# gMLP projection contracted in two halves over five open accumulators, with modulation blocks 0 and 2 loaded first

## The chip, the cores and the metric

The kernel runs on one core of a Trainium2 chip. The metric is the device time of one execution, in microseconds; lower is better. PE is the matrix engine, DVE the vector engine, ACT the scalar engine, POOL the general one; SP only issues DMAs. All data are 32-bit floats.

## The reference, cut to what matters

One step of a diffusion backbone: 128 context tokens and 512 latent tokens, 1024 channels. The change concerns the first part of it:

```python
sh1, sc1, gt1, sh2, sc2, gt2 = jnp.split(mod, 6, axis=-1)    # mod = silu(c) @ ada_w + ada_b
h = _rmsnorm(x, lp['norm1_g']) * (1 + sc1) + sh1
p = h @ lp['w_in']
pa, pb, pc = jnp.split(p, [COLS_A, COLS_A + COLS_B], axis=-1)
...
u, vg = jnp.split(jax.nn.gelu(pb), 2, axis=-1)
```

Context tokens take their modulation from `c_ctx`, latent tokens from `c`. `pb`, 512 columns, feeds the gMLP branch; `pc` feeds the convolution branch, `pa` the scan. Behind them follow the scans, an output projection, a grouped mixture of experts and a last norm.

## The kernel before, in words

Every engine has its own program, written out in the order in which it runs; semaphores named by strings join them (`up` counts one up, `at` gives the value to wait for). Tokens are handled in five tiles `t` of 128, tile 0 being the context. Channels are handled in eight blocks `k` of 128.

**Parameters.** ACT issues 13 small DMAs that fill the rows of `prow` and `crow`: `c_ctx` and `c` first, `conv_w` last (L2205, L2217). PE waits for all 13, turns both to columns (L2352, L2353), DVE copies them to `pcol`, and ACT makes `silu_c` (L2221).

**Norm.** `x_rms` (ACT, L2228) sums squares of a token tile and makes `rstd`; `xnorm` (DVE, L2286) scales the tile; `xn_T` (PE, L2369) turns it in two halves of four blocks.

**Modulation.** `ada_w` comes in 12 blocks of 512 columns, 2 MiB each. Blocks 0 and 1 are the shift of this norm, blocks 2 and 3 its scale; blocks 0 and 2 belong to channels 0 to 511, blocks 1 and 3 to the rest. `ada_mm` (PE, L265 the bias, L271 the 32 products, shown as 64 instructions) makes a block, `ada_row` (DVE, L237) copies it, `ada_cols` (PE, L278) turns it. After all four, DVE makes `modT` and `gain` (L2293, L2296).

**gMLP projection** (`proj` chunk 4). ACT (L211, `h1_act`, blocks 0 to 3) and DVE (L2303, blocks 4 to 7) scale and shift the turned tile into `h1T`; PE multiplies its eight blocks with the weights (L2391) into bank 2 or 3; ACT applies gelu (L2235). The next tile is turned behind these matmuls.

**Ring.** `RING` lists the order in which `ada` and `proj` weight blocks share four slots of 2 MiB. SP loads in that order (`ring_load`) and waits before each load until the slot's former block was last used; a wait holds up everything behind it on SP. `xin` holds two token tiles, so `x_load` 2 to 4 wait for an earlier tile's norm.

**Tiles after it.** `tile_mm` (L694 context, L695 latent) makes 19 more blocks of 128 columns; the convolution's four (chunk 5) come first. Their results are all that the convolution on DVE (from L2329) and the later stages wait for. Later `ada_mm` calls stand between the tiles (`BEFORE_TILE`).

```python
                    for t in range(NT):
                        pe.wait_ge(*at("h1T_act", (t, 0)))
                        pe.wait_ge(*at("h1T_dve", (t, 1)))
...
                        if t + 1 < NT:
                            xn_T(t + 1)
```

## Time and profile before

| | |
|---|---|
| median of 3 runs | 872.54 us (872.40 to 872.63) |
| the profiled execution | 872.2 us; its span 870.4 us |
| PE busy over the span | 744.4 us (86%) |
| DVE, ACT, POOL busy | 479.5, 265.3, 50.7 us |
| first PE instruction | at 13.71 us |
| gMLP projection on PE | from 34.20 us, next stage from 79.13 us |

The span is what the profiler sees between the first and the last instruction; the 1.8 us beside it are outside. A PE instruction of 32-bit floats shows as two in a trace (x16 for eight matmuls). Busy time of PE contains modelled ends, so lengths are best read from one start to the next.

### The profile page before, as it was taken

What the parts mean: (1) busy time and instruction counts of PE and PEld (TensorE: products, weight loads), DVE (VectorE), ACT (ScalarE), POOL (GpSimd) and SP (SyncE); (2) the same over time, 40 slices, a digit from 0 to 9 for tenths busy, and PEclk for the clock granted to TensorE, in tenths of its full rate; (3) what the DMA queues carried; (4) which work ended last, traced back from release to release, by engine and by line L of the source; (5) the groups of instructions that cost most, each with busy time, mean ns of one, the idle gap of its engine ahead of it and who ended that gap; (6) DMA issues with size and microseconds to landing.
All of it is one profiled execution on the core that took longest, in us unless ns stands there. A gap on an engine that the chain in (4) does not pass through costs nothing. (4 is left out here: it accounts for less than half of the span.)

```text
span 870.4 us, 18538 instructions
## 1 busy us (share of the span) xinstructions
PE 744.4 (86%) x7710; PEld 450.8 (52%) x7710; DVE 479.5 (55%) x1066; ACT 265.3 (30%) x570; POOL 50.7 (6%) x89
## 2 busy tenths in 40 slices
PE   1889999999999768988989897999935999999960
PEld 1544555656556357777777786445533433333320
DVE  0221069975259987897999776353463233233322
ACT  1251112323464383575563452111210000000003
POOL 4000000000000000000000000100001022221120
PEclk9999999899999876978989999899955999999995
DMA  9893052216212000000000009721128999999957
GB/s 340 313 292 111 1 194 105 90 51 241 99 48 114 25 2 30 2 3 5 4 9 2 10 3 352 243 101 49 49 97 335 428 314 350 363 372 365 278 142 266
DMA packets 41037, 134.89 MB, mean 155 GB/s; under 512 B 6239, under 2 KB 8806, under 8 KB 36582
## 3 DMA queue, kind: packets, MB, share of 16 engines
q1 hardware_dynamic: 36676, 118.89, 36.7%
q0 software_dynamic: 4032, 14.68, 6.9%
q8 instruction: 64, 1.05, 0.5%
q14 instruction: 23, 0.19, 0.1%
q10 hardware_dynamic: 242, 0.08, 0.0%
HBM read 116.83 MB, written 17.33 MB: 154 GB/s over the span
## 5 line engine op out<-in xcount | busy, mean ns | idle before, releaser
L695 PE MATMUL banks<-arena 128*128 128x512 f32 x304 | 156.6, 597 | 0.0
L2054 PE MATMUL banks<-arena 128*64 128x512 f32 x448 | 101.1, 605 | 2.5 <-ACT arena L1626 0.8
L694 PEld LDWEIGHTS banks<-arena 128*128 128x128 f32 x304 | 56.9, 192 | 69.4 <-issue 69.2
L2054 PEld LDWEIGHTS banks<-arena 128*64 128x64 f32 x448 | 34.0, 140 | 66.7 <-issue 64.8
L694 PE MATMUL banks<-arena 128*128 128x128 f32 x304 | 60.7, 281 | 0.0
L1913 DVE TENSOR_TENSOR arena<-arena,banks 128x256 f32<-128x256 f32 x14 | 5.9, 422 | 89.4 <-ACT arena L1632 89.4
L552 DVE SCALAR_TENSOR_TENSOR arena<-arena 128x640 f32<-128x640 f32 x60 | 48.7, 881 | 0.0
L1632 ACT ACTIVATE arena<-banks 128x256 f32<-128x256 f32 x14 | 5.4, 383 | 140.1 <-PE banks L2054 140.1
L695 PEld LDWEIGHTS banks<-arena 128*128 128x128 f32 x304 | 46.6, 194 | 0.0
L2391 PE MATMUL banks<-arena 128*128 128x512 f32 x80 | 35.5, 597 | 7.8 <-ACT arena L211 6.2
L981 DVE TENSOR_TENSOR arena<-arena 128x30 f32<-128x30 f32 (+14 forms) x120 | 39.9, 332 | 4.1
L1973 PE MATMUL banks<-arena,catBC 128*128 128x512 f32 x80 | 37.9, 631 | 4.9 <-issue 4.9
L978 DVE TENSOR_TENSOR arena<-arena 128x30 f32<-128x30 f32 (+14 forms) x120 | 39.3, 327 | 2.5
L1973 PE MATMUL banks<-arena,rkvT 128*128 128x512 f32 x80 | 35.3, 594 | 0.0
L1009 DVE TENSOR_TENSOR arena<-banks,causal_mask 128x512 f32<-128x512 f32 x40 | 25.7, 683 | 13.7 <-PE banks L1116 12.7
L1928 DVE SCALAR_TENSOR_TENSOR arena<-banks,loraT,arena 128x512 f32<-128x512 f32 x28 | 19.7, 747 | 24.2 <-PE banks L2080 20.8
L2080 PE MATMUL banks<-catBC,arena 128*64 128x512 f32 x64 | 29.2, 598 | 1.6 <-DVEq L1415 1.6
L564 DVE TENSOR_TENSOR arena<-arena 128x641 f32<-128x641 f32 x15 | 12.4, 824 | 32.2 <-ACT arena L644 32.2
L1565 POOL DMA_INDIRECT sum_rows<-arena,loraT x14 | 22.0, 1568 | 132.8 <-DMA sum_rows<-arena,loraT 75.6
L2080 PE MATMUL banks<-rkvT,arena 128*64 128x512 f32 x64 | 29.2, 599 | 0.0
L641 ACT ACTIVATE arena<-banks 128x128 f32<-128x128 f32 x15 | 4.2, 278 | 81.3 <-PE banks L695 81.3
L1973 PEld LDWEIGHTS banks<-arena,catBC 128*128 128x128 f32 x80 | 15.9, 204 | 23.9 <-issue 23.8
(369 smaller groups left out, 1410.1 us busy)
## 6 DMA issues: line engine op xcount, KB each, us to landing
arena<-in_moe_w_gu_dram SPq DMA_DIRECT2D x16, 2048.0 KB, 13.1
arena<-in_ada_w_dram SPq DMA_DIRECT2D x11, 2048.0 KB, 9.4
arena<-in_w_in_dram SPq DMA_DIRECT2D x5, 2048.0 KB, 10.2
arena<-in_moe_w_down_dram SPq DMA_DIRECT2D x8, 1024.0 KB, 9.2
arena<-modulations SPq DMA_DIRECT2D x8, 512.0 KB, 9.2
catBC<-in_moe_w_down_dram SPq DMA_DIRECT2D x4, 1024.0 KB, 5.6
rkvT<-in_moe_w_down_dram SPq DMA_DIRECT2D x4, 1024.0 KB, 9.1
sum_rows<-arena SPq DMA_DIRECT2D x5, 512.0 KB, 2.6
```

Source lines behind the costliest of these rows:

```text
L552: v.scalar_tensor_tensor(dst, src, ccol[:, 2 * k + c:2 * k + c + 1], dst, ALU.mult, ALU.add) \
L694: T_.matmul(ctx_[:, 0:P], w, h1T[:, k, 0:P], start=(k == 0), stop=(k == KD - 1))
L695: x = T_.matmul(lat[:, :], w, h1T[:, k, P:T], start=(k == 0), stop=(k == KD - 1))
L978: v.tensor_tensor(t, vsub[:, j + 1:32, j:j + 1].to_broadcast([P, n, j]), vsub[:, j:j + 1, 0:j].to_broadcast([P, n, j]), ALU.mult).then_inc ...
L981: v.tensor_tensor(vsub[:, j + 1:32, 0:j], vsub[:, j + 1:32, 0:j], t, ALU.add).then_inc(*up("inverse_step", ("sub_add", m, j)))
L1009: v.tensor_tensor(dst, t[:, :, :, w, :], gmask[:, w, :, :, :].rearrange("p i d n -> p (i d) n").unsqueeze(1).to_broadcast([P, 2, 4, 64]), ...
L1565: g.indirect_dma_start(sum_dram, bass.IndirectOffsetOnAxis(ap=sum_u[:, i:i + 1], axis=0), yrow[:, i % 2, :], None, compute_op=ALU.add).the ...
L1928: v.scalar_tensor_tensor(yrow[:, i % 2, cs], ps[5 + hf][:, :], slot_gate[:, i:i + 1], gate_row[:, i % 2, cs], ALU.mult, ALU.mult) \
L1973: x = T_.matmul(ps[6 + hf][:, :], lhs, wout[:, i, hf * 512:(hf + 1) * 512], start=(i == 0), stop=(i == KD - 1))
L2054: x = T_.matmul(ps[2 + s][rows, :], hT[:, s, c, rows], wgu[buffer_of(i, l)][:, c, :], start=(c == 0), stop=(c == KD - 1))
L2080: x = T_.matmul(ps[5 + hf][rows, :], actT[:, s, c * P:(c + 1) * P][:, rows], wdn[buffer_of(i, l)][:, c, hf * 512:(hf + 1) * 512], start=(c ...
L2391: x = T_.matmul(ps[2 + t % 2][:, :], h1T[:, k, t * P:(t + 1) * P], wslot(n)[:, k, :], start=(k == 0), stop=(k == KD - 1))
```

## The change

What was done in one piece for all eight channel blocks is done in two halves.

- **Condition vectors alone.** `c_ctx` and `c` have their own semaphore `cond_landed`, stand in rows 0 to 15 of `prow`, and are turned by themselves (L2414); `silu_c` reads them where PE left them. The other parameters are turned later, behind the first `ada_mm`.
- **Order of loads.** Blocks 0 and 2 of `ada_w` come first, then blocks 0 to 3 of the projection's weights (1 MiB), token tiles 1 to 3, block 1, token tile 4, block 3, and the other half of the weights. Token tiles 2 and 3 land in the still unused `gl`, so no load of them waits for a norm.
- **Five accumulators.** `proj_b(t, k0)` multiplies two channel blocks for tile `t` into bank 2 + t, which stays open. Blocks 0 to 3 of all tiles come first, with the turns of the next tile and blocks 1 and 3 of the modulation between them; blocks 4 to 7 of all tiles come after that.
- **Who scales.** Blocks 0 to 3 are scaled by DVE alone (`h1_dve`, L2334). ACT copies blocks 4 to 7 raw into `h1T` (`turned_rows`, L214); they are scaled in place at the end, for all tiles, two blocks by ACT (`late_h1_act`, L223) and two by DVE (`late_h1_dve`, L2341).
- **gelu** runs for all five tiles at the end; the first two tiles of the convolution wait for it (L711), as they reuse banks 4 to 7.
- The load behind the projection (`ada` 4, and `proj` 3 behind it on SP) now reuses the projection's slot and so waits for its end. Two semaphores are merged into others.

```diff
+        FIRST_MODS = [0, 2, 1, 3]
+        RING = [("ada", 0), ("ada", 2), ("proj", 4), ("ada", 1), ("ada", 3), ("proj", 5), ("ada", 4), ("proj", 3), ("ada", 5), ("proj", 1),
...
+        xbuf = [xin[:, 0, :], xin[:, 1, :]] + [gl[:, 2 * i:2 * i + 2, :].rearrange("p t n -> p (t n)") for i in range(2)] + [xin[:, 0, :]]
+        def x_sem(t):
+            return f"x_landed{(0, 1, 0, 2, 0)[t]}"
+
...
+        def turned_rows(act, t):
+
+            act.wait_ge(*at("xn_T", (t, 1)))
+            nc.scalar.copy(h1T[:, 4:8, t * P:(t + 1) * P], ps[1][:, :].rearrange("p (k q) -> p k q", k=4)).then_inc(*up("h1T_act", ("raw", t)))
...
+        def late_h1_act(act, gi):
+
+            act.wait_ge(*at("gain1", 1))
+            act.wait_ge(*at("mod1", 1))
+            act.wait_ge(*at("h1T_act", ("raw", NT - 1)))
+            for k in range(4, 6):
+                cols = h1T[:, k, LATE_COLS[gi]]
+                nc.scalar.activation(cols, cols, ACT.Identity, bias=modT[:, SH1, k, gi:gi + 1], scale=gain[:, 0, k, gi:gi + 1]) \
+                    .then_inc(*up("h1T_act", ("late", gi)))
...
             n = RING.index(("proj", c))
             if k == 0:
                 pe.wait_ge(*at(f"ring_landed{slot(n)}", n))
+                if i < 2:
+                    pe.wait_ge(*at("gelu", 3 + i))
...
+                elif j == 4:
+                    src = A["w_in"][0].rearrange("(k p) n -> p k n", p=P)[:, :, C0[j]:C0[j] + CW[j]]
+                    if half:
+                        sp.wait_ge(*at(f"ring_landed{slot(n)}", (n, 0)))
+                    ks = slice(4 * half, 4 * half + 4)
+                    sp.dma_start(wslot(n)[:, ks, :], src[:, ks, :]).then_inc(*up16(f"ring_landed{slot(n)}", (n, half)))
...
             x_load(0)
+            sp.dma_start(adab, A["ada_b"][0].rearrange("(j g q) -> g j q", j=12, g=4)).then_inc(*up16("ada_b_landed"))
             ring_load(0)
-            sp.dma_start(adab, A["ada_b"][0].rearrange("(j g q) -> g j q", j=12, g=4)).then_inc(*up16("ada_b_landed"))
-            for n in range(1, 5):
-                ring_load(n)
+            ring_load(1)
+            ring_load(2)
             x_load(1)
             x_load(2)
+            x_load(3)
+            ring_load(3)
+            x_load(4)
+            ring_load(4)
+            ring_load(2, half=1)
             sp.dma_start(wsrow, A["gmlp_ws"][0].rearrange("g p q -> p g q")).then_inc(*up16("ws_landed"))
-            x_load(3)
-            x_load(4)
             for n in range(5, len(RING)):
...
+                act.dma_start(prow[s:s + n, :], ap).then_inc(*up16("cond_landed" if name in ("c", "c_ctx") else "params_landed"))
...
-            act.wait_ge(*at("pcol"))
+            act.wait_ge(*at("param_T", "conditions"))
             for gi, n in enumerate(("c_ctx", "c")):
                 s, w = PR[n]
-                a.activation(silu_c[:, :, gi], pcol[:, s:s + w], ACT.Silu).then_inc(*up("silu_c"))
+                a.activation(silu_c[:, :, gi], ps[0][:, s:s + w], ACT.Silu).then_inc(*up("silu_c"))
...
             x_rms(0)
-            h1_act(act, 0)
+            turned_rows(act, 0)
             x_rms(1)
             x_rms(2)
-            h1_act(act, 1)
-            gelu(0)
+            turned_rows(act, 1)
             x_rms(3)
-            h1_act(act, 2)
+            turned_rows(act, 2)
             x_rms(4)
-            gelu(1)
-            h1_act(act, 3)
-            gelu(2)
-            h1_act(act, 4)
-            gelu(3)
+            turned_rows(act, 3)
+            turned_rows(act, 4)
+            late_h1_act(act, 0)
+            late_h1_act(act, 1)
+            act.wait_ge(*at("xn", 3))
+            for t in range(4):
+                gelu(t)
             act.wait_ge(*at("param_T", "spatial"))
             gelu(4)
...
+            def mod_cols(half):
+                dve.wait_ge(*at("mod_row_used", FIRST_MODS[2 * half + 1]))
+                mt = ps[0][:, 0:2 * P].rearrange("p (w k c) -> p w k c", w=2, k=4)[:, :, :, 0:2]
+                ks = slice(4 * half, 4 * half + 4)
+                v.tensor_copy(modT[:, 0:2, ks, :], mt).then_inc(*up("mod1", half))
...
+            def h1_dve(t):
+                gi = min(t, 1)
+                dve.wait_ge(*at("xn_T", (t, 0)))
+                for k in range(4):
+                    v.tensor_scalar(h1T[:, k, t * P:(t + 1) * P], ps[7][:, k * P:(k + 1) * P],
+                                    gain[:, 0, k, gi:gi + 1], modT[:, SH1, k, gi:gi + 1], ALU.mult, ALU.add) \
+                        .then_inc(*up("h1T_dve", (t, 0)))
...
+            def late_h1_dve(gi):
+                for k in range(6, 8):
+                    cols = h1T[:, k, LATE_COLS[gi]]
+                    v.tensor_scalar(cols, cols, gain[:, 0, k, gi:gi + 1], modT[:, SH1, k, gi:gi + 1], ALU.mult, ALU.add) \
+                        .then_inc(*up("h1T_dve", ("late", gi)))
...
+            ada_row(dve, 2)
+            mod_cols(0)
+            h1_dve(0)
+            xnorm(1)
+            h1_dve(1)
+            xnorm(2)
+            h1_dve(2)
+            xnorm(3)
+            ada_row(dve, 1)
+            h1_dve(3)
+            xnorm(4)
+            h1_dve(4)
+            ada_row(dve, 3)
+            mod_cols(1)
+            dve.wait_ge(*at("h1T_act", ("raw", NT - 1)))
+            late_h1_dve(0)
+            late_h1_dve(1)
+            dve.wait_ge(*at("param_T", "spatial"))
+            v.tensor_copy(wsT.rearrange("p g q -> p (g q)"), ps[1][:, :]).then_inc(*up("wsT"))
...
-            pe.wait_ge(*at("params_landed"))
+            pe.wait_ge(*at("cond_landed"))
             pe.wait_ge(*at("ident", 0))
-            T_.transpose(ps[0][:, 0:NPR], prow, ident[0:NPR, 0:NPR])
-            T_.transpose(ps[0][:, 128:128 + 2 * CONV_K], crow, ident[0:2 * CONV_K, 0:2 * CONV_K]).then_inc(*up("param_T", "vectors"))
+            T_.transpose(ps[0][:, 0:16], prow[0:16, :], ident[0:16, 0:16]).then_inc(*up("param_T", "conditions"))
...
+            def vectors_T():
+                pe.wait_ge(*at("params_landed"))
+                T_.transpose(ps[6][:, 0:NPR], prow, ident[0:NPR, 0:NPR])
+                T_.transpose(ps[6][:, 128:128 + 2 * CONV_K], crow, ident[0:2 * CONV_K, 0:2 * CONV_K]).then_inc(*up("param_T", "vectors"))
...
-            def xn_T(t):
+            def xn_T(t, hf):
                 pe.wait_ge(*at("xn", t))
-                for hf in range(2):
-                    n = 2 * t + hf
-                    if n >= 4:
-                        q = ((n - 4) // 2, (n - 4) % 2)
-                        pe.wait_ge(*at("h1T_dve" if hf else "h1T_act", q))
-                    for i in range(4):
-                        x = T_.transpose(ps[4 + n % 4][:, i * P:(i + 1) * P], xn[:, t % 2, (4 * hf + i) * P:(4 * hf + i + 1) * P],
-                                         ident[:, :])
-                    x.then_inc(*up("xn_T", (t, hf)))
...
+                if t and hf:
+                    pe.wait_ge(*at("h1T_act", ("raw", t - 1)))
+                elif t:
+                    pe.wait_ge(*at("h1T_dve", (t - 1, 0)))
+                for i in range(4):
+                    x = T_.transpose(ps[1 if hf else 7][:, i * P:(i + 1) * P], xn[:, t % 2, (4 * hf + i) * P:(4 * hf + i + 1) * P],
+                                     ident[:, :])
+                x.then_inc(*up("xn_T", (t, hf)))
...
+            def proj_b(t, k0):
+                half, gi = k0 // 4, min(t, 1)
+                pe.wait_ge(*at(f"ring_landed{slot(NB)}", (NB, half)))
+                if half:
+                    pe.wait_ge(*at("h1T_act", ("late", gi)))
+                pe.wait_ge(*at("h1T_dve", ("late", gi) if half else (t, 0)))
+                if t == 4 and k0 == 0:
+                    pe.wait_ge(*at("pcol"))
+                for k in range(k0, k0 + 2):
+                    x = T_.matmul(ps[2 + t][:, :], h1T[:, k, t * P:(t + 1) * P], wslot(NB)[:, k, :], start=(k == 0), stop=(k == KD - 1))
+                if k0 == KD - 2:
+                    x.then_inc(*up("proj_B", t))
+
+            xn_T(0, 0)
+            xn_T(0, 1)
             pe.wait_ge(*at("silu_c"))
-            for j in range(4):
-                ada_mm(pe, j)
-                if j:
-                    ada_cols(pe, j - 1)
+            ada_mm(pe, 0)
+            vectors_T()
+            ada_cols(pe, 0)
+            ada_mm(pe, 2)
+            ada_cols(pe, 2)
+            proj_b(0, 0)
+            xn_T(1, 0)
+            proj_b(0, 2)
+            xn_T(1, 1)
+            proj_b(1, 0)
+            xn_T(2, 0)
+            proj_b(1, 2)
+            xn_T(2, 1)
+            proj_b(2, 0)
+            xn_T(3, 0)
+            proj_b(2, 2)
+            ada_mm(pe, 1)
+            ada_cols(pe, 1)
+            xn_T(3, 1)
+            proj_b(3, 0)
+            xn_T(4, 0)
+            proj_b(3, 2)
+            xn_T(4, 1)
+            ada_mm(pe, 3)
+            proj_b(4, 0)
             ada_cols(pe, 3)
+            proj_b(4, 2)
+            ws_T()
+            for t in range(NT):
+                proj_b(t, 4)
+                proj_b(t, 6)
```

The opening of PE's program (banks are PSUM; L2352, L2353 turn the parameters, L2369 the first token tile, L265 and L271 make a modulation block). Before:

```order
L2352 MATMUL banks<-ident,arena 128x89
L2353 MATMUL banks<-ident,arena 128x62
L2369 MATMUL banks<-ident,arena 128x128 x8
L265 MATMUL banks<-arena 128x128
L271 MATMUL banks<-arena 2x128 x32
L265 MATMUL banks<-arena 128x128
L271 MATMUL banks<-arena 2x128 x32
L278 MATMUL banks<-ident,arena 128x128
```

Now L2414 turns the condition vectors, L2435 the token tile, L287 and L293 make a modulation block, L303 turns it, L2418 and L2419 turn the other parameters, L2450 is the projection:

```order
L2414 MATMUL banks<-ident,arena 128x16
L2435 MATMUL banks<-ident,arena 128x128 x8
L287 MATMUL banks<-arena 128x128
L293 MATMUL banks<-arena 2x128 x32
L2418 MATMUL banks<-ident,arena 128x89
L2419 MATMUL banks<-ident,arena 128x62
L303 MATMUL banks<-ident,arena 128x128
L287 MATMUL banks<-arena 128x128
L293 MATMUL banks<-arena 2x128 x32
L303 MATMUL banks<-ident,arena 128x128
L2450 MATMUL banks<-arena 128x512 x2
```

The turn of the many parameters moved behind the first modulation block, and the projection begins after two blocks in place of four.

The middle of PE's program, where block 3 of the modulation (L287, L293, L303) stands now; L2425 turns the gMLP's spatial matrices, and the twenty matmuls behind it are channel blocks 4 to 7 of all tiles:

```order
L2450 MATMUL banks<-arena 128x512 x2
L2435 MATMUL banks<-ident,arena 128x128 x4
L287 MATMUL banks<-arena 128x128
L293 MATMUL banks<-arena 2x128 x32
L2450 MATMUL banks<-arena 128x512 x2
L303 MATMUL banks<-ident,arena 128x128
L2450 MATMUL banks<-arena 128x512 x2
L2425 MATMUL banks<-ident,arena 128x128 x4
L2450 MATMUL banks<-arena 128x512 x20
```

Before, L2391 was eight matmuls in a row for each tile, with eight turns (L2369) between, and nothing of the modulation:

```order
L2391 MATMUL banks<-arena 128x512 x8
L2369 MATMUL banks<-ident,arena 128x128 x8
L2391 MATMUL banks<-arena 128x512 x8
L2369 MATMUL banks<-ident,arena 128x128 x8
L2358 MATMUL banks<-ident,arena 128x128 x4
L2391 MATMUL banks<-arena 128x512 x8
```

The turns and two modulation blocks now split the first half of the matmuls into pairs, and the second half runs in one piece.

SP's loads, before (`in_w_in` are projection weights, `in_ada_w` modulation weights, `in_x_sample` the latent token tiles):

```order
L2108 DMA arena<-in_x_prompt_dram 128x1024
L2127 DMA arena<-in_ada_w_dram 128x8x512
L2138 DMA arena<-in_ada_b_dram 4x12x128
L2127 DMA arena<-in_ada_w_dram 128x8x512 x2
L2124 DMA arena<-in_ada_w_dram 128x4x512
L2125 DMA arena<-in_ada_w_dram 128x4x512
L2130 DMA arena<-in_w_in_dram 128x8x512
L2108 DMA arena<-in_x_sample_dram 128x1024 x2
L2143 DMA arena<-in_gmlp_ws_dram 128x4x128
L2108 DMA arena<-in_x_sample_dram 128x1024 x2
```

and now:

```order
L2138 DMA arena<-in_x_prompt_dram 128x1024
L2173 DMA arena<-in_ada_b_dram 4x12x128
L2157 DMA arena<-in_ada_w_dram 128x8x512 x2
L2163 DMA arena<-in_w_in_dram 128x4x512
L2138 DMA arena<-in_x_sample_dram 128x1024 x3
L2157 DMA arena<-in_ada_w_dram 128x8x512
L2138 DMA arena<-in_x_sample_dram 128x1024
L2154 DMA arena<-in_ada_w_dram 128x4x512
L2155 DMA arena<-in_ada_w_dram 128x4x512
L2163 DMA arena<-in_w_in_dram 128x4x512
L2184 DMA arena<-in_gmlp_ws_dram 128x4x128
```

Half a block of projection weights and three token tiles moved ahead of the third modulation block.

## Rows read from the trace of the kernel before

**Rows 1.** PE in order of time, 13 to 80 us: start, length, engine, line.

```profile
13.71 0.41 PE L2352 MATMUL banks<-ident,arena 89*128 89x89 f32 x1 [13.71 <-DMA arena<-in_conv_w_dram]
...
18.66 1.97 PE L2369 MATMUL banks<-ident,arena 128*128 128x128 f32 x8 [4.25 <-DVE arena L2286]
20.57 0.79 PE L265 MATMUL banks<-arena 4*128 4x128 f32 x2
21.29 2.69 PE L271 MATMUL banks<-arena 128*2 128x128 f32 x64
...
28.98 0.48 PE L265 MATMUL banks<-arena 4*128 4x128 f32 x2
29.39 1.93 PE L271 MATMUL banks<-arena 128*2 128x128 f32 x64
...
31.73 0.33 PE L278 MATMUL banks<-ident,arena 128*128 128x128 f32 x1 [0.15 <-DVE arena L237]
34.20 7.11 PE L2391 MATMUL banks<-arena 128*128 128x512 f32 x16 [2.14 <-ACT arena L211]
41.15 1.04 PE L2369 MATMUL banks<-ident,arena 128*128 128x128 f32 x8
...
79.13 0.38 PE L694 MATMUL banks<-arena 128*128 128x128 f32 x2
```

**Rows 2.** Groups by line, 34.2 to 79.2 us, PE and its weight loads (PEld).

```profile
L2391 PE MATMUL banks<-arena 128*128 128x512 f32 x80 | 35.5, 597 | 7.8 <-ACT arena L211 6.2 <-DVE arena L2303 1.5
L2369 PE MATMUL banks<-ident,arena 128*128 128x128 f32 x32 | 4.1, 273 | 0.0
...
L2391 PEld LDWEIGHTS banks<-arena 128*128 128x128 f32 x80 | 14.8, 190 | 25.5 <-issue 19.0 <-ACT arena L211 6.5
```

**Rows 3.** PE's longest wait from 79 to 290 us: total, times, longest.

```profile
PE banks L2425 <- DVE arena L250: 1.6, 1, 1.6
```

**Rows 4.** DVE in order of time, opening.

```profile
6.04 0.30 DVE L2270 COPY ident<-arena 128x128 f32<-128x128 f32 x1 [4.78 <-POOL arena L2178]
...
31.39 0.29 DVE L237 COPY arena<-banks 128x128 f32<-128x128 f32 x1 [2.24 <-PE banks L271]
32.10 0.19 DVE L2293 COPY mod_cols<-banks 128x32 f32<-128x32 f32 x1 [0.42 <-PE banks L278]
32.32 0.24 DVE L2296 SCALAR_TENSOR_TENSOR gain_cols<-mod_cols,param_cols 128x8 f32<-128x8 f32 x2
32.60 1.36 DVE L2303 TENSOR_SCALAR arena<-banks,gain_cols,mod_cols 128x128 f32<-128x128 f32 x4
36.12 0.75 DVE L2286 TENSOR_SCALAR arena<-arena,rstd 128x1024 f32<-128x1024 f32 x1 [2.15 <-ACT rstd L2231]
```

**Rows 5.** ACT in order of time, opening.

```profile
14.87 0.31 ACT L2221 ACTIVATE arena<-param_cols 128x8 f32<-128x8 f32 x2 [7.85 <-DVE arena L2274]
...
34.61 1.06 ACT L2228 ACTIVATE arena<-arena 128x1024 f32<-128x1024 f32 x1 [0.50 <-DMA arena<-in_x_sample_dram]
```

**Rows 6.** Transfers issued in 0 to 20 us: count, KB each, us to landing.

```profile
arena<-in_ada_w_dram SPq DMA_DIRECT2D x3, 2048.0 KB, 14.5
...
arena<-in_x_prompt_dram SPq DMA_DIRECT2D x1, 512.0 KB, 3.4
```

**Rows 7.** The same view for 1.2 to 1.7 us: the first weight load alone.

```profile
arena<-in_ada_w_dram SPq DMA_DIRECT2D x1, 2048.0 KB, 9.4
```

**Rows 8.** Stages: busy time of PE, PEld, DVE, ACT, POOL; granted clock, DMA.

```profile
34.20:79.20 45.00, 39.37 (x117) 19.22 (x118) 10.70 (x36) 17.46 (x35) 0.00 (x0) 1.00 0.62 193
...
166.30:173.10 6.80, 6.80 (x67) 5.75 (x70) 6.80 (x11) 0.00 (x0) 0.00 (x0) 0.50 0.00 0
```

**Rows 9.** PE in order of time, 160 to 176 us.

```profile
163.68 6.46 PE L2425 MATMUL banks<-arena 128*128 128x64 f32 x40 [1.57 <-DVE arena L250]
...
170.79 3.03 PE L271 MATMUL banks<-arena 128*2 128x128 f32 x64
```

**Rows 10.** Groups by line, 0 to 130 us: the first conv work on DVE.

```profile
L2329 DVE TENSOR_TENSOR arena<-arena 128x640 f32<-128x640 f32 x2 | 1.6, 825 | 41.1 <-ACT arena L631 41.1
```

More of the change, by code:

```diff
@@ L167, in build @@
         C0 = {c: c * 512 if c < 4 else COLS_A + (c - 4) * 512 for c in range(6)}
-        RING = [("ada", j) for j in range(4)] + [("proj", 4), ("proj", 5), ("ada", 4), ("proj", 3), ("ada", 5), ("proj", 1),
+        FIRST_MODS = [0, 2, 1, 3]
+        RING = [("ada", 0), ("ada", 2), ("proj", 4), ("ada", 1), ("ada", 3), ("proj", 5), ("ada", 4), ("proj", 3), ("ada", 5), ("proj", 1),
                                                  ("ada", 6), ("ada", 7), ("proj", 0), ("ada", 8), ("ada", 9), ("proj", 2),
@@ new lines, in mod_cols @@
+            def mod_cols(half):
[3 more added lines that the diff above has]
+                v.tensor_copy(modT[:, 0:2, ks, :], mt).then_inc(*up("mod1", half))
+                dve.wait_ge(*at("mod1", half))
+                o = PR["norm1"][0] + 4 * half
+                for gi in range(2):
+                    v.scalar_tensor_tensor(gain[:, 0, ks, gi], modT[:, SC1, ks, gi], 1.0, pcol[:, o:o + 4], ALU.add, ALU.mult) \
+                        .then_inc(*up("gain1", half))
+                dve.wait_ge(*at("gain1", half))
```

133 lines of the change are left out of this document (50 added, 83 removed).

## The prediction

> **What bounds the kernel now.** I read PE in order of time first, since PE is busy 86% of the span, and looked at what ends its gaps. The opening has three [rows 1]. PE does nothing until 13.71 us, when the last of 13 parameter loads (`conv_w`) is in. It then waits 4.25 us for the first normed token tile, because `silu_c` stands ahead of that norm on ACT and starts at 14.87 [rows 5]. Then come four modulation blocks, a chain through DVE [rows 4], and the projection starts at 34.20. Its stage lasts until 79.13, when the first tile of the next stage starts. PE's work in it is 35.5 us of projection and 4.1 us of token turns, with 7.8 us of waits for ACT and DVE, since each tile is turned, scaled and multiplied one after the other [rows 2].
>
> What follows 79.13 hangs on this stage. The first convolution work on DVE sat idle 41.1 us until an ACT copy of a PE tile [rows 10], and PE's longest wait from 79 to 290 us is 1.6 us, for DVE [rows 3]. Nothing there is released by a clock or an early load. So I count when the first tile starts, and take the rest as moved with it.
>
> **The opening after the change.** PE needs `c_ctx`, `c` and the identity. The identity copy ends at 6.34 [rows 4]. The landing of the two vectors has no row. They are issued first on ACT's queue; the 512 KB token tile issued beside them landed after 3.4 us [rows 6], the last parameter was in at 13.71. That bounds their effect: nothing, if they are in by 6.34, and 7.4 us at worst. I take the identity as the limit, since `c` is 4 KB and leaves beside the tile, and keep the other end.
>
> - Turning the vectors takes 0.41 us [rows 1], so `silu_c` starts near 6.8 where it started at 14.87 [rows 5]: 8.07 us earlier. The norm of tile 0 follows unchanged, so its turn starts at 18.66 - 8.07 = 10.6 and modulation block 0 (bias at 20.57, products at 21.29 before) at 13.2 [rows 1]. Its weights are in: issued at 1.3, landed after 9.4 [rows 7].
> - It ends near 16.0. The other parameters' two turns stand behind it (their loads were in at 13.71); at 0.41 us each and 0.33 us for turning block 0, block 2 starts near 17.1 with its bias (0.4 us) and ends at 19.4 (1.93 us of products [rows 1]). Its weights now stand where the second load stood, at 2.3 + 14.5 = 16.8 [rows 6]: no wait, with half a microsecond to spare.
> - The chain behind it is that of before: the last products ended at 31.32, then a copy, a turn, `modT`, `gain` and four scalings [rows 4], and PE started at 34.20. ACT no longer scales beside DVE, and DVE's four scalings ended at 33.96. So I take 2.75 us, and the projection starts at **22.1**, 12.1 us earlier. Its weights' first half is 1 MiB behind 16.8; the first two loads landed 6.1 us apart (10.7 and 16.8), so it is in at 19.9.
>
> **The projection stage.** The work on PE up to the first tile:
>
> - 35.5 us of projection [rows 2]: the same 40 matmuls.
> - Turns of token tiles 1 to 4, 4.1 us [rows 2], and the four of the spatial matrices, half a tile's 1.04 us [rows 1]: 4.6 us.
> - Modulation blocks 1 and 3, moved here: each 0.48 us of bias, 1.93 us of products and 0.33 us of turn [rows 1], so 2 x 2.74 = 5.5 us.
> - One new wait. After block 1, DVE copies the row (0.29 us) while PE has nothing else, then PE turns it and half of tile 3 (0.85 us) while DVE scales tile 3 (1.36 us [rows 4]) behind that copy. PE waits 0.4 + 0.6 = 1.0 us.
> - The stage is cut into some 18 pieces. Where no wait stands at a change of work in the trace before, the next start is early by a modelled overlap (34.20 + 7.11 is past 41.15 [rows 1]), so a change costs nothing that shows. From above I bound it by a weight load that is not covered, 0.19 us [rows 2], which makes 3.4 us. I take 0.5 us, close to the row that shows nothing.
>
> Together 47.1 us: the first tile starts at 22.1 + 47.1 = **69.2**, where it started at 79.13.
>
> What I cost at nothing, with its cover: the old waits, 7.8 us [rows 2], vanish because the next tile's turn, scaling and norm run beside two pairs of matmuls (0.89 us a matmul, 7.11 over eight; 1.78 us a pair). A scaling (1.36 us) fits under one pair and half a turn (2.3 us); without the cover each tile loses 1.4 us. The late scalings wait for block 3: `modT` and `gain` (0.4 us), then two small blocks on each of DVE and ACT, 0.34 us each on DVE (1.36 over four [rows 4]) and on ACT at most twice that: 1.8 us, under one pair and the spatial turns (2.3 us). The 512-wide ones follow under the first tile's second half (3.6 us). Transfers, at 6.1 us for 2 MiB: token tile 1 is in at 21.4. Before, its norm ended 2.3 us after ACT took it up (34.61 to 36.12 and 0.75 [rows 4, 5]), so it is normed at 23.7, needed at 23.9: the least slack of all. Modulation blocks 1 (30.5, needed at 35) and 3 (38, needed at 44) and token tile 4 (32) have more, the second half of the weights (41, needed at 51) most. On SP, `ada` 4 and `proj` 3 move behind the end of the projection, at 69; together with `ada` 5 they are 5.5 MiB, 17 us, and the first is wanted after four tiles (eight times 640 columns each, at 0.89 us per 512), 35 us later.
>
> **The sum.** 79.13 - 69.2 = 9.9 us. Against the profiled execution of 872.2 us (span 870.4) that is 862.3; its time lies 0.3 us under the median of the runs, so against that I forecast 872.5 - 9.9 = **862.6 us**.
>
> **The clock of PE.** At 18.66 eight turns took 1.97 us, and from 41.15 on 1.04; the first modulation block 2.69 us, later ones 1.93 [rows 1]. The granted clock was 1.00, the 2.4 GHz level, throughout 34 to 79, with 7.8 us of waits in it; between 166.3 and 173.1 it was 0.50, after an idle 1.57 us and forty narrow matmuls, and came back during a modulation block [rows 8, 9]. So I expect the slow opening to end with block 0, as it did before, and the stage behind 22.1 to stay at the upper level. The Trainium skill, "TensorE: Matmul & The Clock Gate", section "A second HAM failure mode: psum-queue depth-cycling", speaks against this change: work that cycles through PSUM banks leaves PE idle in so many small gaps that the clock falls and rises again and again. The old stage, with a gap in every tile, does not bear that out; by the rule the time would go the way of the third rival.
>
> **The rivals.**
>
> 1. *The clock drops once.* PE idles from 19.4 to 22.1 but for one turn, or block 0 does not lift the clock. Then a stretch of 3 to 7 us (as long as that of 166.3 to 173.1, or half of it) runs at the 1.2 GHz level and loses half its length: 1.5 to 3.5 us, so 864.1 to 866.1 us. For it: the gap is a little longer than the 2.14 us at 34.20, with less around it. Chance 0.18.
> 2. *A load is late*: the condition vectors beyond 6.3, or token tile 1 beyond 21.6. Each microsecond costs one, up to the bound of 7.4: 863 to 870 us. Against it: the tile beside them landed at 4.2. Chance 0.08.
> 3. *Slower: the clock keeps toggling in the interleaved stage.* Every microsecond of work at the lower level costs one more. From 9.9 us of such work on, a fifth of the stage, the kernel is slower than before; half of the stage would make it 886 us. Against it: PE has fewer and shorter gaps than in the old stage, which kept 1.00 [rows 8]. Chance 0.03.
> 4. *The gain is swallowed later*, at a wait that does not move with the first tile: 870 to 872.5 us. Against it stand the waits of rows 3 and 10. Chance 0.04.
>
> **How the numbers follow.** The forecast, 860.5 to 864, has 0.67 (its low end: pieces cost nothing, the new wait is covered, and the later clock falls a little better). The range 860.0 to 866.5 adds the first rival and the near part of the second. A measurement here tells 0.2%, 1.7 us, from no change. Slower is the third rival and a little of any late load: 0.04; the fourth gives most of the same: 0.03; faster 0.93.
>
> **What would show it.** Right: PE's first turn near 6.4, the projection's first matmul near 22, no wait over 0.7 us between it and the first tile, that tile (L721) near 69, and every later stage about 10 us earlier. Wrong: a PE wait for a load in the opening, pairs of matmuls at 3.6 us in place of 1.78, a granted clock of 0.50 before 69, or a first tile at 69 with an end that did not move.

## The result, and the profile after

| | before | after |
|---|---|---|
| first comparison, median of 4 runs each | 872.59 us (872.40 to 875.48) | **858.64 us** (858.12 to 863.61) |
| ratio, 95% interval | | 0.9839 [0.9804, 0.9873] |
| all runs of the two unaltered kernels beside each other, here and below | 57 runs, median 873.02, mean 873.4 (867.32 to 879.71) | 16 runs, median 861.50, mean 861.7 (858.12 to 868.65) |
| profiled execution; its span | 872.2; 870.4 us | 858.79; 857.1 us |
| mean granted clock over that span | 0.921 | 0.931 |
| PE busy | 744.4 us | 738.0 us |
| projection starts; first tile | 34.20; 79.13 us | 23.94; 70.42 us |

The change is faster, by 14 us in the first comparison and by 11.7 us between the means of all runs. The forecast was 862.6 us with a range of 860.0 to 866.5. The recorded 858.64 lies below that range, and a single kernel's runs spread over more than 10 us, which the few runs shown ahead of the prediction did not tell.

PE in order of time, changed kernel, opening and projection stage (start, length, engine, line):

```profile
6.48 0.26 PE L2414 MATMUL banks<-ident,arena 16*128 16x16 f32 x1 [6.48 <-DVE half_ones L2311]
11.77 1.97 PE L2435 MATMUL banks<-ident,arena 128*128 128x128 f32 x8 [5.03 <-DVE arena L2316]
...
14.39 3.59 PE L293 MATMUL banks<-arena 128*2 128x128 f32 x64
...
19.23 1.93 PE L293 MATMUL banks<-arena 128*2 128x128 f32 x64
...
23.94 2.37 PE L2450 MATMUL banks<-arena 128*128 128x512 f32 x4 [2.04 <-DVE arena L2334]
26.10 1.06 PE L2435 MATMUL banks<-ident,arena 128*128 128x128 f32 x4
26.96 2.78 PE L2450 MATMUL banks<-arena 128*128 128x512 f32 x4
...
30.01 1.88 PE L2450 MATMUL banks<-arena 128*128 128x512 f32 x4
...
41.05 0.33 PE L303 MATMUL banks<-ident,arena 128*128 128x128 f32 x1 [0.42 <-DVE arena L258]
...
42.41 1.95 PE L2450 MATMUL banks<-arena 128*128 128x512 f32 x4 [0.60 <-DVE arena L2334]
...
53.25 17.33 PE L2450 MATMUL banks<-arena 128*128 128x512 f32 x40
70.42 0.38 PE L721 MATMUL banks<-arena 128*128 128x128 f32 x2
```

These answer to [rows 1]. PE's first turn comes 7.2 us earlier, the token turn 6.9, the projection 10.3, the first tile 8.7. The only waits inside the stage are the two of 0.42 and 0.60 us around modulation block 1. The first two pairs of matmuls take 2.37 and 2.78 us, later ones 1.88.

ACT in order of time, opening of the changed kernel (ACTq rows are its DMA issues):

```profile
4.24 1.56 ACTq L2244 DMA_DIRECT2D arena<-in_r_k_dram  x1
...
6.44 0.28 ACTq L2256 DMA_DIRECT2D arena<-in_conv_w_dram  x1
6.75 1.28 ACT L2260 ACT_TABLE_LOAD   x1 [6.75 <-issue]
8.04 0.25 ACT L2260 ACTIVATE arena<-banks 128x8 f32<-128x8 f32 x2
```

The condition vectors were turned by 6.74, but `silu_c` started at 8.04. ACT was busy issuing the 13 small loads until 6.72, since the issue of `r_k` took 1.56 us here and 0.33 before, and then loaded its function table, 1.28 us. In the kernel before, the same load lay hidden in the wait for the parameters, which [rows 5] passes over; ACT there:

```profile
5.74 1.28 ACT L2221 ACT_TABLE_LOAD   x1 [5.74 <-issue]
```

Stages of the changed kernel: busy time of PE, PEld, DVE, ACT, POOL; granted clock; DMA:

```profile
25.40:28.70 3.30, 3.30 (x9) 1.64 (x8) 1.50 (x5) 0.21 (x1) 0.00 (x0) 0.50 1.04 395
28.80:70.40 41.60, 40.58 (x241) 20.94 (x240) 10.56 (x40) 10.99 (x19) 0.00 (x0) 1.00 0.52 173
308.70:322.20 13.50, 6.84 (x233) 5.66 (x228) 8.93 (x14) 7.31 (x14) 0.00 (x0) 0.50 0.01 2
```

The clock dropped once, just behind the 2.04 us pause ahead of the projection, and stayed at the upper level for the rest of the stage.

**Where the 13.3 us between the two spans came from.** The first tile brings 8.7. The next 3.2 appear where [rows 9] stood. PE in the changed kernel, same place:

```profile
154.96 4.68 PE L2518 MATMUL banks<-arena 128*128 128x64 f32 x40 [1.56 <-DVE arena L271]
159.57 0.48 PE L287 MATMUL banks<-arena 4*128 4x128 f32 x2
159.98 1.93 PE L293 MATMUL banks<-arena 128*2 128x128 f32 x64
161.84 0.49 PE L721 MATMUL banks<-arena 128*128 128x128 f32 x2
```

The same pause (1.56 us, 1.57 before) and the same 40 narrow products, but at the 2.4 GHz level: 4.68 us in place of 6.46, and the block behind them 1.93 in place of 3.03. From here the lead is 11.9 us. The last 1.4 us come between 320 and 346 us. The clock reads 0.50 over 17.0 us there in the kernel before, with 3.4 us more from 343.8 on, and over 13.5 us in the changed one (308.7 to 322.2, above). Before:

```profile
319.90:336.90 17.00, 9.92 (x268) 8.51 (x262) 11.07 (x20) 7.47 (x14) 0.00 (x0) 0.50 0.02 5
```

From 346 us on the lead stays near 13.3 us. So 4.6 us of the 13.3 lie at places that the change does not touch. Two theories: **A**, where the low-clock stretches fall differs from one execution to the next, whatever the kernel, and the first comparison caught a lucky one; **B**, the changed kernel, by its content or by running 9 us earlier, removes the stretch at the spatial product for good.

### The profile page after: what moved, and what is told of

Same layout as the page of the kernel before. It is cut to its first block and busy times, and to the rows that moved or that the text cites. A ratio compares the mean times of both kernels' runs of the same rounds, so it can differ in the third digit from the quotient of the medians.

```text
span 857.1 us, 18558 instructions
## 1 busy us (share of the span) xinstructions
PE 738.0 (86%) x7711; PEld 444.9 (52%) x7711; DVE 480.9 (56%) x1073; ACT 260.8 (30%) x557; POOL 50.7 (6%) x89
## 5 line engine op out<-in xcount | busy, mean ns | idle before, releaser
L722 PE MATMUL banks<-arena 128*128 128x512 f32 x304 | 156.8, 598 | 0.0
L2450 PE MATMUL banks<-arena 128*128 128x512 f32 x80 | 37.7, 613 | 2.6 <-DVE arena L2334 2.6
L2391 DVE TENSOR_TENSOR arena<-arena 128x640 f32<-128x640 f32 x2 | 1.6, 824 | 50.3 <-ACT arena L656 50.3
## 6 DMA issues: line engine op xcount, KB each, us to landing
arena<-in_ada_w_dram SPq DMA_DIRECT2D x11, 2048.0 KB, 11.7
```

The costliest lines, as they stand in the source:

```text
L722: x = T_.matmul(lat[:, :], w, h1T[:, k, P:T], start=(k == 0), stop=(k == KD - 1))
L2450: x = T_.matmul(ps[2 + t][:, :], h1T[:, k, t * P:(t + 1) * P], wslot(NB)[:, k, :], start=(k == 0), stop=(k == KD - 1))
```

## The experiments

**The changed kernel again, unaltered.**

> The changed kernel once more, unaltered. In the profiles the first tile started 8.7 us earlier than before, but the end came 13.3 us earlier: 3.0 us were added where the clock was at 0.50 from 166 to 173 us in the kernel before and not in this one, 1.6 us where a low stretch near 320 us was shorter. Theory A (placement): whether a given pause lowers the clock depends on when it falls, so executions of one kernel may differ by whole low stretches: most near 858.5 us, some 3 to 5 us above, with a lower mean clock. Theory B (content): the change took the pauses away, so every execution is within 0.5 us of 858.5.

Measured: 861.71 us, median of 6 (859.72 to 863.38), ratio 0.9864 [0.9822, 0.9906]; before ran from 868.99 to 879.71 beside it. PE in its profile:

```profile
13.89 2.58 PE L293 MATMUL banks<-arena 128*2 128x128 f32 x64
...
18.52 1.93 PE L293 MATMUL banks<-arena 128*2 128x128 f32 x64 [0.89 <-DMA arena<-in_ada_w_dram]
...
23.22 1.95 PE L2450 MATMUL banks<-arena 128*128 128x512 f32 x4 [2.03 <-DVE arena L2334]
...
68.01 0.39 PE L721 MATMUL banks<-arena 128*128 128x128 f32 x2
...
152.57 6.40 PE L2518 MATMUL banks<-arena 128*128 128x64 f32 x40 [1.57 <-DVE arena L271]
```

And its stages:

```profile
23.20:68.00 44.80, 43.76 (x250) 22.72 (x251) 12.92 (x45) 13.06 (x25) 0.00 (x0) 1.00 0.64 214
155.30:162.00 6.70, 6.70 (x68) 5.65 (x71) 6.70 (x11) 0.00 (x0) 0.00 (x0) 0.50 0.00 0
```

The program is the same, but now the stage has no low stretch and the spatial product has one. That is A. It also shows the stage undisturbed: 44.8 us, with a first tile 11.1 us earlier than in the kernel before. From start to start, the projection's matmuls take 34.7 us of it, the turns 4.2, the two modulation blocks 4.9 and the two waits 1.0.

PE's 0.89 us wait is for block 2's weights. Their load, alone in the view, landed 16.4 us after its issue, at 18.48, where the second load of the kernel before needed 14.5 [rows 6]:

```profile
arena<-in_ada_w_dram SPq DMA_DIRECT2D x1, 2048.0 KB, 16.4
```

**Both kernels moved by less than a microsecond.** One unused product ahead of the first tile, in each:

```diff
+                    if i == 0:
+                        pe.wait_ge(*at("const", "all"))
+                        for _ in range(1):
+                            T_.matmul(ps[0][:, :], ident[:, :], below.rearrange("p a b -> p (a b)")[:, 0:512], start=True, stop=True)
```

> The kernel before, with one extra 128x512 matmul (0.87 us, its result unused) on PE just ahead of the first tile. Theory A (placement): the extra work only moves the stages; the low stretch at the spatial products may go, and then the kernel is about 2 us faster in spite of added work (872.5 + 0.9 - 3.0 = 870.4 us). Theory B (content): 872.5 + 0.9 = 873.4 us, with the low stretch from 167 to 174 us still there.

Measured: 876.15 us, median of 12 (871.89 to 883.82), ratio 1.0039 [1.0002, 1.0075]; first tile 0.8 us later, low stretch at the spatial product still there (166 to 176 us).

> The changed kernel with the same extra matmul ahead of the first tile. Theory B (content): 858.6 + 0.9 = 859.5 us. Theory A (placement): 859.5 us where no low stretch comes back, 862 to 864 us where the one at the spatial products (near 156 us) does.

Measured: 863.27 us, median of 6 (861.47 to 867.02), ratio 0.9883 [0.9839, 0.9926]. Its profile, of 864.1 us, has a low stretch at the start of the projection (23.5 to 26.9) and one at the spatial product (156.6 to 166.9). The shift moved both medians up by more than its 0.9 us, but by no more than the runs spread, so the times decide nothing. The changed kernel's profile speaks for A once more; that of the kernel before, where the stretch stayed, is what B expected too.

**The pause ahead of the projection filled.** Two unused 128x512 products stand in it:

```diff
             ada_cols(pe, 2)
+            pe.wait_ge(*at("const", "all"))
+            for _ in range(2):
+                T_.matmul(ps[5][:, :], ident[:, :], below.rearrange("p a b -> p (a b)")[:, 0:512], start=True, stop=True)
             proj_b(0, 0)
```

> The changed kernel with two extra 128x512 matmuls (1.7 us, result unused) in the 2 us in which PE waits for the first scaling, at 21.9 to 23.9 us. If that pause caused the low clock from 25.3 to 28.8 us, the clock stays at 1.00, the projection still starts near 24.0, its first pieces take 1.88, 0.60, 1.88 us in place of 2.37, 1.06, 2.78, and the first tile starts at 70.4 - 1.8 = 68.6 us. The end follows to 856.8 us if later stages keep their clock (theory B); by theory A it can lie anywhere from 856 to 861 us. If the pause was not the cause, the first tile stays at 70.4.

Measured: 860.42 us, median of 6 (859.72 to 863.40), ratio 0.9852 [0.9810, 0.9894], which is not told apart from the 861.71 us of the unaltered changed kernel beside it. In its profile the products cover the pause and delay nothing, and the first pair runs at the upper level:

```profile
21.40 1.88 PE L2464 MATMUL banks<-below_diagonal,ident 128*128 128x512 f32 x4
23.59 1.95 PE L2450 MATMUL banks<-arena 128*128 128x512 f32 x4 [0.31 <-DVE arena L2334]
```

The first tile starts at 68.38 and the clock stays up until 275 us. Still the profiled run took 862.88 us, since longer low stretches came after that (17 us around 306 to 323).

**The condition vectors alone** (that part of the change put into the kernel before; the loads, the projection and the rest stay as they were):

```diff
-            pe.wait_ge(*at("params_landed"))
+            pe.wait_ge(*at("cond_landed"))
...
-            T_.transpose(ps[0][:, 0:NPR], prow, ident[0:NPR, 0:NPR])
...
+            T_.transpose(ps[0][:, 0:16], prow[0:16, :], ident[0:16, 0:16]).then_inc(*up("param_T", "conditions"))
```

> The kernel before with one part of the change alone: the condition vectors turned by themselves, the other parameters behind the first modulation block; loads, projection and everything else as before. Theory (the loads bound this part alone): PE starts its modulation near 13.5 us, but the fourth block of weights lands only near 27.6 us, so the projection starts near 31.5 (34.2 before), the first tile near 76.5 us (79.1), a gain of 2.6 us. Rival (the opening is bound by PE's chain, and the early vectors bring all they can alone): first tile near 72 us, a gain of 7.

Measured: 873.70 us, median of 12, ratio 1.0015 [0.9992, 1.0038]: nothing. PE in its profile:

```profile
11.11 1.97 PE L2374 MATMUL banks<-ident,arena 128*128 128x128 f32 x8 [4.37 <-DVE arena L2276]
...
22.59 3.22 PE L271 MATMUL banks<-arena 128*2 128x128 f32 x64 [2.37 <-DMA arena<-in_ada_w_dram]
...
33.53 8.69 PE L2398 MATMUL banks<-arena 128*128 128x512 f32 x16 [3.58 <-DMA arena<-in_w_in_dram]
```

PE turns the first tile 7.5 us earlier and then waits for weights three times: 2.37 us for the third modulation block, 0.41 for the fourth, 3.58 for the projection's. It starts the projection 0.7 us earlier than before, and a low stretch takes that back (8.69 us for eight matmuls in place of 7.11). That loads would bind was expected; that the last of them is the projection's own 2 MiB, and that it leaves next to nothing, was not.

**The change without the early vectors.** PE waits for all 13 parameters again:

```diff
             pe.wait_ge(*at("cond_landed"))
+            pe.wait_ge(*at("params_landed"))
```

> The changed kernel, with PE waiting for all 13 parameter loads before it turns the condition vectors, as the kernel before did. Theory: the opening starts at 13.7 in place of 6.5 us, less the 0.9 us in which block 2 waited for its weights; the first tile starts near 68.0 + 6.3 = 74.3 us, 4.8 us earlier than before, so the two parts (2.6 and 4.8) bring together 3.7 us more than each alone, because the early vectors need the load order and the other way round. Rival (the parts add up): 71 us.

Measured: 868.96 us, median of 9, ratio 0.9947 [0.9928, 0.9966], 4.1 us under the median of before. In its profile PE starts at 15.08:

```profile
15.08 0.25 PE L2415 MATMUL banks<-ident,arena 16*128 16x16 f32 x1 [15.08 <-DMA arena<-in_conv_w_dram]
...
30.43 3.57 PE L2451 MATMUL banks<-arena 128*128 128x512 f32 x4 [2.03 <-DVE arena L2334]
```

Its first tile is at 76.92; with the undisturbed stage of 44.8 us it would be at 75.2, since a low stretch slows its first pair (3.57 us in place of 1.95). So the halves alone are worth some 4 us, the early vectors alone nothing, and both together 11: vectors that come early pay only when two blocks and half of the projection's weights are all that PE must wait for.

**The kernel before, unaltered, once more.**

> The kernel before, unaltered, for a second profile. Theory A (placement): with another placement of its pauses the low stretches differ from those of the first profile by whole pieces, while the first tile stays within 0.3 us of 79.1, unless a low stretch falls into the opening or the projection stage (then 1.7 us later for each). Theory B (content): the same low stretches, from 166 to 173 us above all.

Measured: 875.06 us in a single run, with two low stretches in the first 200 us, where its first profile had one:

```profile
34.82 8.80 PE L2391 MATMUL banks<-arena 128*128 128x512 f32 x16 [2.15 <-ACT arena L211]
```

and its stages:

```profile
35.10:38.40 3.30, 3.30 (x5) 1.25 (x4) 1.29 (x2) 2.67 (x6) 0.00 (x0) 0.50 0.22 43
168.20:178.30 10.10, 10.10 (x92) 8.08 (x91) 10.10 (x14) 0.27 (x1) 0.00 (x0) 0.50 0.01 2
```

The old kernel has the same weak spot: its 2.15 us pause ahead of the projection is followed by a low stretch here and was not in [rows 8]. The stretch at the spatial product stood there again, as B expected, and was longer (10.1 us against 6.8).

**A version with the leftovers removed.** The activation table is loaded early by a `Silu` on a spare column, the pause ahead of the projection is filled as above, and around modulation block 1 two pairs of steps change places, which takes away the 0.42 and 0.60 us:

```diff
+            act.wait_ge(*at("eps"))
+            a.activation(eps[:, 3:4], eps[:, 0:1], ACT.Silu).then_inc(*up("silu_c", "table"))
...
-            ada_row(dve, 1)
             h1_dve(3)
+            ada_row(dve, 1)
...
-            ada_cols(pe, 1)
             xn_T(3, 1)
+            ada_cols(pe, 1)
```

> The changed kernel with four edits of its own opening: ACT loads its function table right behind the two condition loads; the 2 us pause ahead of the projection is filled with two unused matmuls; DVE scales tile 3 ahead of copying modulation block 1; PE turns the second half of tile 3 ahead of that block's row. Expected: no low clock before the first tile, the 0.6 us wait for the scaling and most of the 0.4 us wait for the row gone, the condition activation near 6.9 us in place of 7.5 to 8.0, and the first tile at 67.0 to 67.5 us (68.0 to 70.4 for the changed kernel). The median then is 859.5 to 860 us against 860.7 over the ten runs of the changed kernel so far; with a spread of 2 us the runs may not tell it apart.

Measured: 859.48 us, median of 5 (857.16 to 862.84), ratio 0.9848 [0.9818, 0.9877]. `silu_c` now starts where PE's turn ends, the token turn 0.66 us earlier than in the changed kernel's first profile, and both waits are gone. ACT in its profile:

```profile
6.78 0.25 ACT L2262 ACTIVATE arena<-banks 128x8 f32<-128x8 f32 x2 [3.54 <-PE banks L2416]
```

and PE:

```profile
38.61 0.32 PE L303 MATMUL banks<-ident,arena 128*128 128x128 f32 x1
38.77 1.89 PE L2452 MATMUL banks<-arena 128*128 128x512 f32 x4
...
66.70 0.38 PE L721 MATMUL banks<-arena 128*128 128x128 f32 x2
```

The first tile is at 66.70, 1.3 us before that of the undisturbed changed kernel. All of that lies in the stage, which takes 43.5 us in place of 44.8, so it is the two swaps. The early table brought nothing that shows: the projection starts at 23.18 us,

```profile
23.18 1.95 PE L2452 MATMUL banks<-arena 128*128 128x512 f32 x4 [0.31 <-DVE arena L2336]
```

and at 23.12 in the second sample below, where four of the six profiles with the table load in its old place have 22.86 to 23.22. The same version a second time:

> The version with the early activation table, the opening pause filled and the two swaps around modulation block 1; without the spatial pause filled, as a second sample of it. Theory: its first tile starts at 66.7, 1.3 to 3.7 us before that of the changed kernel, and the time follows: 857.5 to 860, 2 us below the unaltered kernel of the same call. Rival (a wait behind the first tile takes the gain): the same time as the unaltered kernel.

Measured: 861.90 us, median of 6 (859.31 to 865.96), ratio 0.9859 [0.9823, 0.9896]. The first tile was at 66.65 again, and a low stretch at the spatial product took 3 us back. Over both samples the mean is 861.1 of 11 runs, against 861.7 of 16 for the changed kernel: 1.3 us at the first tile is not to be told apart at the end. The expectation of 2 us was too much.

**The pause ahead of the spatial product filled, in both kernels.** Two unused products stand in the 1.6 us pause of [rows 9]:

```diff
                     if a_i == 4:
+                        pe.wait_ge(*row_made(5))
+                        for _ in range(2):
+                            T_.matmul(ps[0][:, :], ident[:, :], below.rearrange("p a b -> p (a b)")[:, 0:512], start=True, stop=True)
```

> The kernel before with two unused 128x512 products in the 1.6 us pause of PE ahead of the gMLP's spatial product; nothing else is altered. Theory (the pause starts the low-clock stretch): the granted clock stays at 1.00 through that product, which takes 4.7 us in place of 6.5, the modulation block behind it 1.9 in place of 3.0, and the kernel is faster by some 3 us: 869.5 us, ratio 0.9965. Rival (the forty narrow products lower the clock by themselves): the stretch stays, and the time is that of before, 872.7, or 0.2 us above it.

Measured: 871.22 us, median of 12 (868.64 to 874.59), ratio 0.9977 [0.9955, 1.0000]. PE in its profile:

```profile
164.28 1.88 PE L2419 MATMUL banks<-below_diagonal,ident 128*128 128x512 f32 x4
166.00 4.68 PE L2428 MATMUL banks<-arena 128*128 128x64 f32 x40
170.61 0.48 PE L265 MATMUL banks<-arena 4*128 4x128 f32 x2
171.03 1.93 PE L271 MATMUL banks<-arena 128*2 128x128 f32 x64
```

The 40 narrow products are the same and run in 4.68 us, so they do not lower the clock by themselves. That filling the pause is what held the clock, one profile does not show, since some profiles hold it with the pause open. The runs add to it: their median granted clock is 0.927, that of before in the same runs 0.923. With two added products that nothing uses, the kernel was 1.9 us faster than before in the same runs, 2.1 us against the mean of all 57; the interval just reaches 1. The 3 us expected were not reached; what of the rest went into later stretches is open.

> The same two unused products in the changed kernel. Theory: in some executions of the changed kernel the low stretch fell there (155 to 162 us) and cost about 3 us, in others it did not, so filling it is worth 1 to 2 us in the median: 859.5 us, and the runs spread less. Rival (the narrow products themselves): no gain against the unaltered kernel in the same call, 861.

Measured: 861.03 us, median of 6 (859.03 to 862.01), ratio 0.9847 [0.9816, 0.9878]. The 40 products take 4.68 us in its profile too; ahead of the projection, where its pause is open, there is a low stretch (22.4 to 25.8).

> The changed kernel unaltered once more, beside three kernels with a filled pause. Theory (the time of one kernel moves by some 3 us with where low-clock stretches fall): 858 to 864 us, median near 861, ratio to before 0.985 to 0.988. Rival (the 858.6 of the first runs is the kernel's true time, the others were disturbed): a median of 858.6 plus or minus 1.

Measured: 861.82 us, median of 6 (860.15 to 868.65), ratio 0.9879 [0.9839, 0.9919], with a low stretch at the start of the projection and one at the spatial product. PE in its profile:

```profile
153.99 6.32 PE L2518 MATMUL banks<-arena 128*128 128x64 f32 x40 [1.56 <-DVE arena L271]
160.24 0.79 PE L287 MATMUL banks<-arena 4*128 4x128 f32 x2
160.96 3.18 PE L293 MATMUL banks<-arena 128*2 128x128 f32 x64
```

In this execution no small DMA issue was slow, and ACT started `silu_c` at 6.83 with the table load where the change left it:

```profile
6.83 0.25 ACT L2260 ACTIVATE arena<-banks 128x8 f32<-128x8 f32 x2
```

The version with the spatial pause filled, run beside it, spreads over 3.0 us and not over 8.5, but its median is only 0.8 us lower, which does not tell the two apart. The rival that 858.6 is the changed kernel's true time falls with this third sample: 861.8 after 861.7.

**All profiles together.** At the spatial product a low stretch stands in 9 of 12 profiles with the pause open (4 of 4 of kernels built on the one before, 5 of 8 on the changed one) and in none of 2 with it filled. Ahead of the projection, on the changed kernel, it is 5 of 6 open and none of 3 filled; with the 2.1 us pause of the kernel before it is 2 of 4. Together that is 16 of 22 open and none of 5 filled. So few profiles do not exclude that the change makes the stretch at the spatial product rarer (5 of 8 against 4 of 4). And over all timed runs, by each run's mean granted clock:

| granted clock of the run | before: runs, median | after: runs, median | difference |
|---|---|---|---|
| 0.927 and more | 6, 870.37 us | 5, 858.79 us | 11.6 us |
| 0.922 to 0.926 | 35, 873.00 us | 7, 861.51 us | 11.5 us |
| 0.921 and less | 12, 876.52 us | 4, 864.36 us | 12.2 us |

(The four runs of before in the first comparison have no clock listed and are left out of this table.) At equal clock the change is worth 11.5 to 12.2 us in each row. Between the first and the last row either kernel differs by about 6 us, half as much.

## Why the prediction was wrong, point by point

- **What bounds the kernel, and that the rest moves with the first tile: right in the mean of the runs.** The lead at the first tile, 11.1 us when undisturbed, is there at the end: 11.7 us over all runs. None of the later waits swallowed it; the fourth rival fell.
- **The opening: right in its chain, 0.9 to 1.8 us too early** (22.1 forecast; 23.94, 23.22 and 22.97 measured in the three profiles of the changed kernel). Three steps failed, each in some of these profiles. "Weights in at 16.8, no wait": the last part of block 2's load was in at 18.75, 18.48 and 18.22. In the second profile PE was on the forecast until then, with block 2's bias at 17.15 (17.1 forecast), and waited 0.89 us, which is most of the delay there. "It ends near 16.0", with block 0's products as long as before (2.69 us): they took 3.59 and 3.40 in the other two, which hides the late load. "`silu_c` starts near 6.8": it started at 8.04 in the recorded profile. The table load was there to be read in the trace of before, ending at 7.02, but it is the issue of 1.56 us that counts, since without a slow issue `silu_c` started at 6.83. Why that load landed later than in the kernel before, from the same place in the queue, is open.
- **The stage: 44.8 us where 47.1 stood.** The failing step is "35.5 us of projection, the same 40 matmuls". That was a busy time with modelled ends in it; from start to start they take 34.7, and the rows of before already gave 41.15 - 34.20 = 6.95 us for eight [rows 1]. The same holds for the turns (4.6 us counted, 4.2 measured) and for blocks 1 and 3 (5.5 counted, 4.9 measured). The new wait of 1.0 us was right to 0.02, in place and size. What the changes of work cost lies within these starts, so the 0.5 us for the pieces was counted on top.
- **Both together** make 11.1 us at the first tile where 9.9 was forecast; two errors of opposite sign partly cancel. With 11.1 the forecast would have been 861.4 us, still inside the range, and all runs have their median at 861.5. So these two steps did not put the recorded time outside; the next did.
- **The range: the step that left the recorded time outside.** It took everything behind the first tile as moved with it, and held the bounds of the change's own terms, with only "the later clock falls a little better" for the clock. The recorded execution lost 1.7 us to a low stretch at the start of the projection (46.5 us for the stage against 44.8) and gained 4.6 us at two places behind it, against a profile of before that had low stretches there. That was luck: the next two sets of the same kernel have their medians at 861.7 and 861.8. The three runs of before, within 0.23 us of each other, I took for the kernel's spread; the spread is 12 us over 57 runs, and the profiled execution of before held a stretch of 0.50 [rows 8] of which I did not ask what its absence would give.
- **The rivals.** The first, one clock drop of 1.5 to 3.5 us in the opening, came in most profiles of the changed kernel, in the place and near the size given (1.7 us), and at 0.18 had too small a chance; its total of 864.1 to 866.1 did not come in the median of the first runs, as the stage was shorter than forecast and the spatial product kept its clock in the recorded one. The second, a late load, came as the 0.89 us, but for weights that it did not name; token tile 1, which it named, was taken up by ACT at 22.50 in that profile (21.4 forecast), and PE did not wait for it. Two of the prediction's own signs of being wrong came: a PE wait for a load in the opening, and a granted clock of 0.50 before the first tile. The third fell: with five banks open the stage held 1.00 over 44.8 us, and in the recorded profile from 28.8 on. The rule of the Trainium skill, "TensorE: Matmul & The Clock Gate", section "A second HAM failure mode: psum-queue depth-cycling", is not borne out here.

Theory B fell, since the unaltered kernel shows the stretch in two of its three profiles. A is borne out by the repeated profiles of the same kernel and by the table above; the filled pauses speak for the pauses as what the stretches follow. What decides, in a given execution, whether a pause of 1.6 or 2.0 us is followed by a low stretch is not settled. The same page of the Trainium skill, section "What's actually happening", says that the point at which the clock rises varies from run to run of the same kernel. The first modulation block agrees: 2.58 us in one profile of the changed kernel and 3.59 in another (see the last section).

No version here is shown to beat the changed kernel. The one with the leftovers removed has the earliest first tile and the lowest single run (857.16 us); its mean lies 0.6 us lower, within the spread.

## What to carry to other kernels

Sum a stage from start to start rather than from busy times, and when an instruction is moved to an earlier place, read what its own engine does there: DMA issues and a function table stood in front of this one. A landing time read from the trace of before need not hold behind the change: here it was 1.4 to 2.0 us later, with the load in the same place of the queue. A part of a change can be worth nothing alone and most of the gain beside another part, so try parts both ways, alone and left out. Before giving a range, look in the profile for stretches at the lower clock that follow a short pause: the time can move by as much as they cost, up and down, and a few agreeing runs do not show it.

## What was not expected of the hardware

- A PE pause of 1.6 to 2.1 us is followed by a stretch at the 1.2 GHz level in some executions and not in others. It cost 1.7 us at the projection and 3.2 us at the spatial product (10.07 us from its start to the next tile in the kernel before, 6.88 in the changed kernel's first profile).
- With two unused 128x512 products in such a pause the granted clock stayed at 1.00 behind it in all five profiles that have them (16 of 22 with the pause open had the stretch), and the kernel before was 1.9 us faster, 0.9977 [0.9955, 1.0000].
- The granted clock reads 1.00 in the opening, where eight turns take 1.97 us (1.04 later) and a modulation block's products 2.52 to 3.60 us (1.93 later). That reading is empty: the trace's record of the clock has its first entry, to 1.00, at 18.51 us in the recorded profile, behind block 0's products, and at 15.28 us in the second, in the middle of them. There they start 46 ns apart ahead of the entry and 25 ns apart behind it. So PE ran at about half its later rate until the first entry; what clock was granted there, the trace does not say.
- One of ACT's small DMA issues, that of `r_k` or of `k_a`, took 0.83 to 1.56 us in six of the seven profiles that have the changed opening with the table load left in its place, where its neighbours take 0.3, and everything behind it on ACT waited for it. None was slow in the kernel before. Why, no row shows.
